# Memory's keys and values by three rounded passes in place of one full product

### What is the reference?

```python
def reference(x, mem, ...):                      # x (1, 1024, 1024), mem (1, 256, 1024), all f32
    h = rms_norm(x, norm_mix_g)
    proj = h @ w_in                              # FoX q|k|v|f, GDN q|k|v|beta|decay|gate
    o_a = rms_norm(forgetting_attention(rms_norm(fq), rms_norm(fk), fv, fox_f + bias), fox_onorm_g)
    o_b = rms_norm(gated_delta_rule(gq, gk, gv, g, beta), gdn_onorm_g) * silu(gz)
    x = x + concatenate([o_a, o_b]) @ w_out
    hq = rms_norm(x, norm_xattn_g)
    hm = rms_norm(mem, mem_norm_g)
    cq = rms_norm(hq @ w_cq, xattn_qnorm_g)      # 4 heads of 128
    ck, cv = split(hm @ w_ckv, 2)                # 256 memory rows, 512 key and 512 value columns
    ck = rms_norm(ck, xattn_knorm_g)
    p = softmax(cq @ ck.T * 128 ** -0.5)
    x = x + (p @ cv) @ w_co
    hf = rms_norm(x, norm_mlp_g)
    return x + square(relu(hf @ w_mlp1)) @ w_mlp2
```

### What does the change do?

The memory products become three passes over rounded halves. `memT` is split into `mem_hi` (ScalarE) and `mem_lo` (VectorE), once, and each quarter of the two weight blocks into `c_hi` (two slots) and the block's own `part_lo` room. Both row tiles are now taken quarter by quarter, where the first tile was done in full before the second. `mem_hi` and `c_hi` lie in rooms that the delta rule has used, so their first writes wait for its scan's last read (`rd`) and for `kq`. The scheduler has new durations and streams for these steps, two tiles of `STREAM` are exchanged, and the ranks are new (left out below, as is the registration of the new steps).

```diff
@@ -62,7 +62,7 @@
 
 GKV = [("g" + "kv"[v], g) for g in range(GH) for v in range(2)]
 FKV = [("f" + "kv"[v], i) for i in range(FT) for v in range(2)]
-STREAM = [(tile[:-1], int(tile[-1])) for tile in """gk0 gv0 fk0 gk1 gq1 gv1 gq0 fq0 fv0 fq3 fk1 fq2 fq1 gk2 gv2 fv1 z0 z1 gq2 gv3 gk3 fk2 fv2 fk3 z3 gq3
+STREAM = [(tile[:-1], int(tile[-1])) for tile in """gk0 gv0 fk0 gk1 gq1 gv1 gq0 fq0 fv0 fq3 fk1 fq2 fq1 gk2 gv2 fv1 z0 z1 gq2 gv3 gk3 fk2 fv2 fk3 gq3 z3
 z2 fv3""".split()]
 SPLIT = [m for m in STREAM if m in GKV or m in FKV]
 OWN_TILES = [m for m in STREAM if m not in SPLIT]
...
@@ -194,12 +196,10 @@
             main += [(("proj", *m, h, k), piece / 2, []) for h in range(2) for k in range(KT)]
         else:
             main.append((m, 2.1, [("D", .3) if m[0] == "gq" else ("A", .37)]))
-    mem = [(("memg",), 0, [("D", 2.2)])]
-    for mt in range(MT):
-        mem += [(("ck", mt, q), 1.72, [] if q < 3 else [("A", .69), ("A", .63), ("D", .69), ("A", .5), ("D", .69)]) for q in range(4)]
-    for mt in range(MT):
-        mem += [(("ckT", mt), .44, [("A", .59)])]
-        mem += [(("cv", mt, q), 1.72, [] if q < 3 else [("A", .69)]) for q in range(4)]
+    mem = [(("ck", mt, q), 1.37, [] if q < 3 else [("A", .69), ("A", .63), ("D", .69), ("A", .5), ("D", .69)])
+           for q in range(QUARTERS) for mt in range(MT)]
+    mem += [(("ckT", mt), .44, [("A", .59)]) for mt in range(MT)]
+    mem += [(("cv", mt, q), 1.37, [] if q < 3 else [("A", .69)]) for q in range(QUARTERS) for mt in range(MT)]
 
     stream("main", main, False)
 
...
@@ -259,6 +259,8 @@
     stream("scan", scan + [(("vnew",), .87, [("A", .59)]), (("qs",), .87, [("D", .69)]), (("iv",), .87, [("D", .69)])], True)
     stream("z", silu_steps("z"), True)
     stream("mem", mem, False)
+    stream("memh", [(("memg",), 0, [("D", 2.29)]), (("memh",), 0, [("A", 2.), ("D", 2.29)])], True)
+    stream("cparts", [(("cpart", n), 0, [("A", 1.05), ("D", 1.22)]) for n in range(2 * QUARTERS)], False)
 
 
     load = 5.9
...
@@ -395,10 +397,18 @@
         after(("silu", "z"), ("z", t))
     after(("memory",), ("proj", *SPLIT[-1], 1, KT - 1))
     after(("memg",), ("memory",))
-    after(("ck", 0, 0), ("load", B_CK), ("memg",), *OWN_TILES)
+    after(("memh",), ("rd", GH - 1, OWN), ("kq",))
+    after(("cpart", 0), ("rd", GH - 1, OWN))
+    after(("ck", 0, 0), ("memh",), *OWN_TILES)
+    for n in range(2 * QUARTERS):
+        (b, name), q = ((B_CK, "ck"), (B_CV, "cv"))[n // QUARTERS], n % QUARTERS
+        after(("cpart", n), ("load", b))
+        after((name, 0, q), ("cpart", n))
+        if n >= C_SLOTS:
+            m = n - C_SLOTS
+            after(("cpart", n), (("ck", "cv")[m // QUARTERS], 1, m % QUARTERS))
     for b in range(EARLY_SLOTS, BLOCKS):
         after(("load", b), *([("mixT", 0), ("mixT", 1)] if b in (B_CO, B_FF) else [last_read(b)]))
-    after(("cv", 0, 0), ("load", B_CV))
     after(("onorm", "f"), ("pv", FH - 1))
     after(("onorm", "g"), ("iv",), ("silu", "z"))
     for h in range(2):
...
@@ -410,7 +420,7 @@
                  (("cqT",), ("xs",)), (("xs",), ("xpT", 0)), (("xpT", 1), ("co",)), (("co",), ("wco", 0)),
                  (("wco", 0), ("wco", 1)), (("wco", 1), ("wco", 2)), (("wco", 0), ("xT", 2, 0)),
                  (("wco", 2), ("norm", 2)), (("wco", 2), ("xT", 2, 1)), (("ff", 0), ("xT", 2, 1)), (("xT", 2, 0), ("ff", 0)),
-                 (("wco", 2), ("ff", 0)), (("xT", 2, 1), ("ff", 2)), (("norm", 2), ("relu", 0)), (("cq", 1), ("cv", 1, 4 - LATE))):
+                 (("wco", 2), ("ff", 0)), (("xT", 2, 1), ("ff", 2)), (("norm", 2), ("relu", 0)), (("cq", 1), ("cv", LATE % 2, 3 - (LATE - 1) // 2))):
         after(b, a)
     after(("cq", 0), ("load", B_CQ))
     after(("xs",), ("ckT", MT - 1))
...
@@ -638,7 +648,10 @@
             return ap, tsb(f"part_lo{i}", [P, QUARTERS, QW_FF], F32R)
 
         blocks = [block_room(i) for i in range(EARLY_SLOTS)]
-        memT = tsb("memT", [P, KT, MEM])
+        raw = ExitStack()
+        memT = sb("memT", [P, KT, MEM], F32, raw)
+        raw.close()
+        mem_lo = tsb("mem_lo", [P, KT, MEM], F32R)
         kx = tsb("kx", [P, XH, MEM])
         vx = tsb("vx", [P, MT, HALF])
         ck = tsb("ck", [P, MT, HALF])
...
@@ -653,6 +666,8 @@
         n_sc = tsb("n_sc", [P, 2, 3])
         x_sc = tsb("x_sc", [P, 6, XH])
         sq_t = tsb("sq_t", [P, D])
+        mem_hi = sb("mem_hi", [P, KT, MEM], F32R, raw)
+        raw.close()
         xg_hi = tsb("xg_hi", [P, KT, P], F32R)
         xg_lo = tsb("xg_lo", [P, KT, P], F32R)
         y = sq_t
...
@@ -662,6 +677,8 @@
         cqT = sb("cqT", [P, HALF], F32, cross)
         xp = sb("xp", [P, XH, MEM], F32, cross)
         xpT = sb("xpT", [P, MT, HALF], F32, cross)
+        c_hi = sb("c_hi", [P, C_SLOTS, QW_FF], F32R, raw)
+        raw.close()
         coT = sb("coT", [P, HALF], F32, cross)
         cross.close()
 
...
@@ -1134,15 +1151,21 @@
                 return lambda k: w[:, HALF * k:HALF * (k + 1)]
 
             def memory_times(b, mt, q):
-                last = (("ck", "cv")[b], mt, 3)
+                last, n = (("ck", "cv")[b], mt, 3), QUARTERS * b + q
                 if q == 0:
-                    pe.wait_ge(sem["memg_done"], 1)
+                    pe.wait_ge(sem["mem_low"], 1)
                     wait_free(pe, *last)
-                w = block_ready((B_CK, B_CV)[b])
-                for k in (2 * q, 2 * q + 1):
-                    op = mm(bank("P%d" % mt), memT[:, k, P * mt:P * (mt + 1)], wide(w)(k), start=(k == 0), stop=(k == KT - 1))
+                pe.wait_ge(sem["c_low"], n + 1)
+                hi, lo = c_hi[:, n % C_SLOTS, :], part_lo[(B_CK, B_CV)[b]][:, q, :]
+                for i in range(2):
+                    k, cols = 2 * q + i, slice(HALF * i, HALF * (i + 1))
+                    for a, (x, w_) in enumerate(passes((mem_hi, mem_lo), (hi, lo))):
+                        op = mm(bank("P%d" % mt), x[:, k, P * mt:P * (mt + 1)], w_[:, cols], start=(k == 0 and a == 0),
+                                stop=(k == KT - 1 and a == 2))
                 if q == 3:
                     signal(op, *last)
+                elif mt:
+                    op.then_inc(sem["c_used"], 1)
 
             def ckT(mt):
                 pe.wait_ge(sem["ck_done"], mt + 1)
...
@@ -1548,6 +1571,27 @@
             def ckT(mt):
                 copy_out(("ckT", mt), kx[:, :, P * mt:P * (mt + 1)], four(bank("P%d" % mt)))
 
+            def memh():
+
+                act.wait_ge(sem["memg_done"], 1)
+                act.wait_ge(*emptied("rd", GH - 1, OWN))
+                act.wait_ge(*emptied("kq"))
+                nc.scalar.copy(mem_hi[:, :, :], memT[:, :, :]).then_inc(sem["mem_high"], 1)
+
+            def cpart(n):
+                b, q = (B_CK, B_CV)[n // QUARTERS], n % QUARTERS
+                act.wait_ge(*loaded(b))
+                if n == 0:
+                    act.wait_ge(*emptied("rd", GH - 1, OWN))
+                if n >= C_SLOTS:
+                    m = n - C_SLOTS
+                    if m % QUARTERS == 3:
+                        act.wait_ge(*full("ck", 1, 3))
+                    else:
+                        before((("ck", "cv")[m // QUARTERS], 1, m % QUARTERS))
+                        act.wait_ge(sem["c_used"], 3 * (m // QUARTERS) + m % QUARTERS + 1)
+                nc.scalar.copy(c_hi[:, n % C_SLOTS, :], blocks[b][:, QW_FF * q:QW_FF * (q + 1)]).then_inc(sem["c_high"], 1)
+
             def cv(mt, q):
                 if q == 3:
                     scaled_out(("cv", mt, 3), vx[:, mt, :], bank("P%d" % mt), m_sc[:, 2, mt:mt + 1])
...
@@ -2085,6 +2129,16 @@
                 dve.wait_ge(sem["memx_loaded"], 16)
                 tt_(memT[:, :, :], memT[:, :, :], bc(vec[:, V_MEM:V_MEM + KT], MEM), ALU.mult).then_inc(sem["memg_done"], 1)
 
+            def memh():
+                dve.wait_ge(sem["mem_high"], 1)
+                tt_(mem_lo[:, :, :], memT[:, :, :], mem_hi[:, :, :].bitcast(F32), ALU.subtract).then_inc(sem["mem_low"], 1)
+
+            def cpart(n):
+                b, q = (B_CK, B_CV)[n // QUARTERS], n % QUARTERS
+                dve.wait_ge(sem["c_high"], n + 1)
+                tt_(part_lo[b][:, q, :], blocks[b][:, QW_FF * q:QW_FF * (q + 1)], c_hi[:, n % C_SLOTS, :].bitcast(F32),
+                    ALU.subtract).then_inc(sem["c_low"], 1)
+
             def ck_(mt, q):
                 if q < 3:
                     return
```

More of the change, by code:

```diff
@@ L84 @@
 HI_SLOTS = 6
+C_SLOTS = 2
 NEGS = 3
@@ L169 @@
 GATE_US = .93
[L170 to L174, removed]
+RANK = {n: i for i, level in enumerate("""conv2 ; norm0 ; conv7 ; conv6 ; conv4 ; tail0 ; fk0 ; conv0 ; fv3 ; scan0 ; ff0 ; fk1 ; unit0 unit1 ; z0 ; load_x0 ;
+negs0 ; attout0 ; acc0 ; fv1 ; unit2 ; out0 ; fk2 ; fv2 ; unit3 ; own0 ; q0 ; gates0 ; fv0 ; conv1 ; att0 ; fq0 ;
+prep0 ; fk3 ; mem0 ; memh0 ; cparts0 ; square0 ; gdnout0 ; x0 ; split0 ; conv5 ; woutf0 ; parts0 ; main0 ; conv3 ;
+load0""".split(";")) for n in level.split()}
```

(8 more changed lines are left out.)

### What did one profiled run look like?

One profiled execution on the slowest core, in us unless ns is written; L12 is line 12 of the kernel. 1 busy time (PEld: TensorE's weight loads), 2 busy tenths in 40 slices (PEclk: granted clock), 3 DMA queues, 4 the chain that ended last, 5 costly groups with the idle time before them and its releaser, 6 DMA issues.

```text
span 539.6 us, 8147 instructions; the slowest of 8 cores (532.7 to 539.6 us)
## 1 busy us (share of the span) xinstructions
PE 503.7 (93%) x3232; PEld 379.0 (70%) x3232; DVE 351.6 (65%) x596; ACT 241.4 (45%) x411; POOL 5.0 (1%) x11
## 2 busy tenths in 40 slices
PE   1999999988999999999998999989899889999997
PEld 0676788777777778888775777775444457888885
DVE  2896876969567674657477677645315227888884
ACT  3825545741313153422541134243306329888882
POOL 0000100000000000000000000000000000000000
PEclk9999999999999999999998999979999899999999
DMA  7912123022101012211100020099799548999911
GB/s 215 316 57 78 41 78 116 2 80 75 46 1 40 2 39 62 96 39 40 39 4 38 2 79 2 1 271 333 260 308 315 188 164 321 304 342 340 344 57 39
DMA packets 9780, 69.77 MB, mean 129 GB/s; under 512 B 1136, under 2 KB 1392, under 8 KB 6800
## 3 DMA queue, kind: packets, MB, share of 16 engines
q1 hardware_dynamic: 9744, 69.26, 38.8%
HBM read 68.73 MB, written 0.52 MB: 128 GB/s over the span
## 4 chain that ended last, share of the span: by engine, by line
PE 79%; DVE 11%; DMA 4%; ACT 4%; issue 2%; SPq 0%; DVEq 0%; ACTq 0%
PE ps L883 27%; PE ps L1261 8%; PE ps L1250 8%; PE ps L1143 4%; PE ps L854 4%; PE ps L848 4%; PE ps L904 3%; PE ps L1161 3%; PE ps L962 3%; PE ps L1118 2%; DMA block<-wblocks 2%; DMA kf<-xt 2%; PE ps L1040 2%; PE ps L1033 2%; PE ps L1100 2%
## 5 line engine op out<-in xcount | busy, mean ns | idle before, releaser
L883 PE MATMUL ps<-x_hi,w_hi 128*128 128x512 f32 x256 | 107.6, 420 | 2.5 <-DVE f_in L1746 0.9
L883 PE MATMUL ps<-x_hi,w_lo 128*128 128x512 f32 x256 | 100.9, 394 | 0.0
L883 PE MATMUL ps<-x_lo,w_hi 128*128 128x512 f32 x256 | 100.7, 393 | 0.0
L2099 DVE TENSOR_TENSOR part_lo<-block,part_hi 128x1024 fp32r<-128x1024 f32 x64 | 74.6, 1222 | 16.5 <-ACT part_hi L1568 16.5
L1568 ACT CAST part_hi<-block 128x1024 fp32r<-128x1024 f32 x64 | 64.1, 1047 | 8.5 <-DMA block<-wblocks 4.2
L883 PEld LDWEIGHTS ps<-x_hi,w_hi 128*128 128x128 f32 x256 | 48.6, 190 | 14.4 <-issue 3.9
L883 PEld LDWEIGHTS ps<-x_hi,w_lo 128*128 128x128 f32 x256 | 48.3, 189 | 10.8
L883 PEld LDWEIGHTS ps<-x_lo,w_hi 128*128 128x128 f32 x256 | 48.6, 190 | 8.0 <-issue 0.2
L1283 ACT ACT_TABLE_LOAD x19 | 24.4, 1283 | 40.6 <-DVE kf L1766 14.8
L1143 PE MATMUL ps<-block,memT 128*128 128x512 f32 x64 | 30.5, 616 | 0.0
L1250 PE MATMUL ps<-part_hi,xg_hi 128*128 128x512 f32 x64 | 26.3, 411 | 0.0
(11 more groups left out here) (303 smaller groups left out, 857.2 us busy)
## 6 DMA issues: line engine op xcount, KB each, us to landing
block<-wblocks SPq DMA_DIRECT2D x22, 2048.0 KB, 14.0
wraw<-wstream SPq DMA_DIRECT2D x28, 512.0 KB, 3.4
x_raw<-xt SPq DMA_DIRECT2D x6, 512.0 KB, 14.1
kf<-xt SPq DMA_DIRECT2D x2, 512.0 KB, 8.2
mem_tok<-memtok SPq DMA_DIRECT2D x2, 512.0 KB, 18.2
memT<-memx SPq DMA_DIRECT2D x1, 1024.0 KB, 7.5
cst<-consts SPq DMA_DIRECT2D x1, 708.0 KB, 14.4
x_own<-x_mine SPq DMA_DIRECT2D x1, 512.0 KB, 25.7
```

The source lines that it names most:

```text
L883: op = mm(bank(bank_of(last)), w[:, k, :], r[:, k, halves[h]], start=(k == 0 and a == 0), stop=(k == KT - 1 and a == 2))
L2099: tt_(part_lo[SLOT[B_FF + n // QUARTERS]][:, n % QUARTERS, :], raw_part(n), part_hi[:, n % HI_SLOTS, :].bitcast(F32), ALU.subtract).then_i ...
```

### How fast was the old version?

| what | before |
|---|---|
| time, median of 3 runs (range) | 542.02 us (540.79 to 544.3) |
| the profiled execution, its span | 541.41 us, 539.6 us |
| PE busy | 503.7 us (93%) |
| DVE, ACT busy | 351.6 us (65%), 241.4 us (45%) |
| L1143, memory's keys and values, f32 | 64 records, 30.5 us |
| chain that ended last | PE 79%, DVE 11%, DMA 4%, ACT 4% |
| memT, from issue to landing | 7.5 us |

### What did the forecast say?

The prediction took TensorE to bound most of the stretch from the last projections to the cross attention's output. Keys 2.2 plus values 1.0 minus split 0.5 made 2.7 us of gain, so 539.3 us, range 536.0 to 543.0.

### What happened to the run time?

About level: a run takes 0.4% less time than it did.

| what | before | after |
|---|---|---|
| time, median of 20 runs | 542.21 us | 540.58 us |
| ratio, undisturbed runs | 1 | 0.996, 95% interval 0.9941 to 0.9979 |
| span of the profiled execution | 539.6 us | 538.3 us |
| DVE busy, ACT busy | 351.6 us, 241.4 us | 362.8 us, 247.9 us |

What follows compares the result with a forecast made beforehand.

Steps and rivals of the forecast that it cites:

- TensorE is relieved of 5.3 us: Memory products: sixteen quarters take 22.2 us as three rounded passes in place of 27.5 us, 5.3 us less for TensorE.
- The split costs 0.5 us: Casts and subtractions for memory and its blocks: 0.5 us charged, for the first key quarter and steps queued behind casts.
- The keys' half: Key products, taken to lie ahead of the first output product: 2.2 us of their 2.65 us saving counted as gain.
- The values' half: Value products in the cross attention: shorter fill mostly opens holes, so 1.0 us of their 2.65 us saving counted.
- The new order: Last projections: their new order was counted as 0 us of gain.
- Holes let the clock fall: Memory products: growing holes lower the clock; with other losses 8.1 against 5.3 us saved, about 545 us; slower by over 1%: 0.07.

### Why the prediction's total held and its terms did not

The forecast was 539.3 us with a range of 536.0 to 543.0; the median was 540.58 us, and by the ratio, 0.996 of 542.2, 2.2 us were gained where 2.7 were forecast. The total came out near, and that was luck: the split cost far more than was charged, and what made up for it lies, by one profiled execution of each kernel, in the smaller spread over the cores, which no term had counted.

**The main cause: three passes save TensorE 5.3 us, and the low parts that they need take most of it back on VectorE, where the last attention head was waiting for that same engine.** With the subtractions left out and the three passes kept, the kernel's ratio was 0.9897 in place of 0.996, 3.4 us less, from two executions; and the stretch from memory's load to the first output product fell from 31.5 to 28.5 us. With the waits for rooms and memory's cast left out as well, on another chip, it was 0.989, and the stretch 28.2 us. The eight casts of the weight blocks on ScalarE stayed in every run, so their price is not known.

- *TensorE is relieved of 5.3 us.* Held: six records took 1.39 us where four f32 records took 1.72, and sixteen such quarters make 5.3 us. The Trainium skill, "FP8 and Floating Point Precision", section "TensorE Precision Notes", says that true FP32 makes four passes through the array. The trace agrees with four against three only in the direction: 1.39/1.72 is 0.81, not 0.75, since a rounded pass takes 0.231 us (1.39/6) and a quarter of an f32 product 0.215 (1.72/8).
- *The split costs 0.5 us, since VectorE and ScalarE are half idle.* This is the term that was mis-sized: 3.0 us in the stretch ahead of the first output product, 3.4 us of time. Half idle said nothing of when. Nor did the split begin before 361.5 us, as was assumed: on core 4 memory's high part was cast from 363.70 us and its low part formed from 366.19. A copy of the last head's probabilities came to stand behind a 1.23 us subtraction and TensorE idled 1.42 us; memory's 2.29 us low part made another 0.78 us; the normalisation behind it held TensorE up for 1.28 us more, of which 0.83 stayed when the low parts were left out.
- *The keys' half is worth 2.2 of 2.65 us.* Wrong in where it counts. With one pass of the keys left out (3.7 us), the stretch ahead of the first output product got 0.2 us shorter of 1.85, the stretch behind it 1.8 of 1.85. Ahead of it the chain of scan, last head and normalisation sets the end on VectorE and ScalarE; the row where normalised values were ready at 382.9 us and read at 384.3 told of the old order, in which all eight key quarters stood there. The changed kernel has four of them between the output products, where nearly each microsecond of TensorE counted. That this move is what let the shorter products pay is argued and not shown: with the old ranks and the new products four key quarters also stood behind the first output product, and that kernel was slower.
- *The values' half fills holes, and is worth 1.0 of 2.65 us.* Right in kind, still too high: with another 3.7 us of the values' work left out the kernel was 0.4 us faster, and its softmax hole grew from 1.99 to 2.92 us; a lower clock took a part that was not measured by itself. From the first query product to the first product with `w_co` the median core took 28.25 us before and 28.5 after, the least disturbed one 27.0 and 28.1. The hole of 1.4 to 3.2 us ahead of the query transpose had closed and one of 1.99 us ahead of the transpose of the probabilities had opened, and the 16 records of the product with `vx` behind it took 3.49 us on core 4 where core 7 took 2.02 before. Nor did the chain of waits run through the memory products all along: before the change it ran through the load, cast and subtractions of a feed-forward block and the query's normalisation from 403.9 to 419.7 us.
- *The new order is worth 0.* Too simple. With the new ranks and exchanged tiles alone the kernel took 8.9 us more, with the new products in the old ranks 13.7 us more (ratios 1.0164 and 1.0253): the ranks gain nothing on the old products, and the new products gained nothing in the old ranks. That the projections themselves gained is not shown.
- *Holes let the clock fall.* This was the way in which the change might have lost, and part of it came true. On the changed kernel's core 0 the granted clock was 0.73 from 369 to 375 us, behind the holes of 1.42 and 0.78 us, and 0.66 from 420 to 435 us, in and behind the softmax holes of 1.99 and 1.74 us; the products with `w_co` up to the feed-forward took 9.6 us there, against 7.2 in the median of the cores. Three cores of eight lost these 2.4 us. The Trainium skill, "TensorE: Matmul & The Clock Gate", Part 1, says that the clock is gated by how busy the array has lately been and that the moment varies from run to run; the trace agrees as far as the cores of one execution go, since core 4, with the same holes ahead of 365.8 and 368.5 us, kept a clock of 1.00 there. That gained core 4 little: it waited 1.28 us for `mixed` instead, and its stretch up to the first output product was 31.3 us against core 0's 31.5.

What stays open is where the remaining 2.2 us lie exactly. In the two profiled executions the least disturbed core had the whole stage, from memory's load to the first feed-forward product, 0.5 us longer after the change (88.3 and 88.8), the median core 0.3 us shorter (90.9 and 90.6), and the worst core 3.5 us shorter (95.3 and 91.8). The kernel before lost up to 3.6 us to low clock and holes between memory's load and the first query product (54.0 to 57.6 us over its cores), the changed one up to 1.3 (53.5 to 54.8). The time is that of the slowest core, so a smaller spread would be the gain; this was not tested by a run of its own. The slowest core of either profiled execution was core 5: its stage took 92.9 us before and 89.1 after, but its memory load went out at 349.5 and 351.9 us, so what happens ahead of the changed steps moves the time by as much as the gain.

These rows are the changed kernel's core 0, the stretches up to the first output product and from the first query product on (us and length, busy time of PE, PEld, DVE, ACT, POOL, clock), and then the two small stretches of low clock:

```profile
345.90:370.00 24.10, 17.34 (x125) 14.32 (x124) 15.21 (x25) 10.64 (x17) 0.00 (x0) 0.98 0.94 294
370.00:377.90 7.90, 7.09 (x32) 5.58 (x30) 6.17 (x10) 4.01 (x8) 0.00 (x0) 0.86 0.99 332
...
400.00:428.60 28.60, 24.20 (x100) 17.40 (x98) 12.47 (x13) 13.87 (x28) 0.00 (x0) 0.91 1.01 329
428.60:438.20 9.60, 9.60 (x19) 4.15 (x20) 3.38 (x5) 2.94 (x6) 0.00 (x0) 0.74 0.55 184
...
369.00:375.00 6.00, 6.00 (x20) 4.80 (x21) 4.65 (x8) 1.64 (x6) 0.00 (x0) 0.73 1.01 333
...
420.00:435.00 15.00, 11.28 (x33) 7.07 (x34) 5.50 (x6) 6.82 (x9) 0.00 (x0) 0.66 0.92 310
```

Up to the first output product TensorE is busy for 17.34 + 7.09 of 32 us, and VectorE for 15.21 + 6.17; the second is no idle engine to put more subtractions on.

### What carries over to other kernels?

A cheaper product was worth its saving here only between steps that wait for nothing but TensorE: 1.8 of 1.85 us between output products, 0.2 of 1.85 beside the last attention head, and 0.4 of 3.7 in the cross attention's holes. Price the helper work by whose queue it stands in at that moment, not by the engine's busy share: one 1.23 us subtraction ahead of a copy idled TensorE for 1.42 us. And where a scheduler places steps by ranks and durations, a change of one without the other gives a third order (eight key quarters ahead of the first output product with the new ranks alone, four with both), so neither can be judged alone.

### What did the runs show that was not expected?

- A rounded pass of 128x512 had a distance of 0.231 us to the next at full clock, a quarter of the f32 product 0.215, so three passes instead of four save 19% and not 25%.
- The granted clock also lay between full and half with TensorE busy throughout: with the new products in the old ranks it was 0.81 from 422.2 to 428.2 us without any hole, and 0.85 over the 10 us around it, and single records took 0.43 us where they take 0.39 at full clock. It was 0.81 for 4.9 us in the run that left out a pass of the values too. The Trainium skill, "TensorE: Matmul & The Clock Gate", Part 1, tells of a peak-current limiter that takes a die to 13/16 of the clock when three of its cores run dense matmuls; the trace agrees with the ratio, 0.81, but no run here varied the number of busy cores. The rows are two stretches and two records of the first of these runs:

```profile
420.00:430.00 10.00, 10.00 (x40) 7.59 (x39) 2.60 (x3) 4.74 (x8) 0.00 (x0) 0.85 1.00 341
422.20:428.20 6.00, 6.00 (x27) 5.00 (x26) 2.60 (x3) 3.92 (x7) 0.00 (x0) 0.81 1.02 330
...
424.17 0.43 PE L1162 MATMUL ps<-c_hi,mem_hi 128*128 128x512 f32 x1
424.43 0.43 PE L1162 MATMUL ps<-part_lo,mem_hi 128*128 128x512 f32 x1
```
